# 24 modulation columns from the first pair of experts to the third mixer, and the norm of its queries behind the attention step

### What is the reference?

```python
def first_block(x, c, ...):
    cs = jax.nn.silu(c)
    for l in range(2):
        ada = cs @ ada_w[l] + ada_b[l]
        sh1, sc1, g1, sh2, sc2, g2 = jnp.split(ada[:, None, :], 6, axis=-1)
        h = rmsnorm(x, norm_mix_g[l]) * (1.0 + sc1) + sh1
        x = x + g1 * token_mixer(h, ...)
        h = rmsnorm(x, norm_ffn_g[l]) * (1.0 + sc2) + sh2
        f = swiglu(h, ...) if l == 0 else moe_swiglu(h, ...)   # 8 experts, D_FF_EXPERT 3584, top 2
        x = x + g2 * f

def token_mixer_2(h, ...):
    q_lat, kv_lat, k_rope, qkv_b, conv_in, gate_logits = split(h @ w_in)
    q_a = rms_norm(q_lat, mla_q_norm_g) @ w_uq
    q_nope = rms_norm(q_a[..., :64], mla_qn_nope_g)      # "the norm of its queries", n_qn in the kernel
    q_pe = apply_rope(rms_norm(q_a[..., 64:], mla_qn_rope_g), cos_a, sin_a)
    kv = rms_norm(kv_lat, mla_kv_norm_g) @ w_ukv
    k_nope = rms_norm(kv[..., :64], mla_kn_nope_g)
    o_a = causal_attention(q_full, k_full, v_a) @ w_mla_o    # lane L_ in the kernel
    o_b = moba_attention(q_b, k_b, qkv[2]) @ w_moba_o        # lane M in the kernel
    u = causal_depthwise_conv(glu_a * sigmoid(glu_g), conv_dw_w, conv_dw_b)   # 31 taps
    o_c = silu(layer_norm(u, ...)) @ w_conv_pw2 + b_conv_pw2
    g = sigmoid(gate_logits)
    return (g[0] * o_a + g[1] * o_b + g[2] * o_c) @ w_out

def second_block(x, c, ...):
    c_act = jax.nn.silu(c)
    for l in range(2):
        mod = c_act @ w_mod[l] + b_mod[l]
        sh1, sc1, g1, sh2, sc2, g2 = jnp.split(mod, 6, axis=-1)
        h = rms_norm(x, mix_norm_g[l]) * (1 + sc1) + sh1
        x = x + g1 * token_mixer_2(h, ...)
        h = rms_norm(x, ffn_norm_g[l]) * (1 + sc2) + sh2
        x = x + g2 * channel_mixer(h, ...)
```

### What does the change do?

The loop of the first pair loses its 24 columns, both the loads on GpSimd and the reductions on VectorE. The third mixer's plan gets them: one each in slots 2 to 5, and one in each of 20 of the slots 22 to 42. They are then reduced with the rows in `c_rows` as layer 3's are. In the plan of both mixers of the second block the finish of the query norm (n_fin of n_qn) goes from ahead of the attention step of slot 16 to behind it; its sum stays where it was.

```diff
--- before.py
+++ after.py
@@ -38,7 +38,6 @@
 SLOT = 4096
 MODS = 3
 EARLY_MODS = 24
-ROUND_MODS = (48 - EARLY_MODS) // 2
 ROUND_RING = 6
 GBANKS = 3
 NEG = -1.0e30
@@ -524,7 +523,7 @@
         mv[0]["mid"] = {4: [ph("n_sum", nm=n_mk), ph("n_turn", nm=n_mq)]}
         slots[12] += [ph("n_turn", nm=n_mk), ph("n_rope", nm=n_mk)]
         slots[14] += [ph("n_sq", nm=n_qn)]
-        slots[16] += [ph("n_sum", nm=n_qn), ph("n_sq", nm=n_qp), ph("n_fin", nm=n_qn)]
+        slots[16] += [ph("n_sum", nm=n_qn), ph("n_sq", nm=n_qp)]
         slots[17] += [ph("n_sq", nm=n_kn)]
         slots[19] += [ph("n_sum", nm=n_kn), ph("n_fin", nm=n_kn)]
         slots[20] += [ph("n_sum", nm=n_qp), ph("n_fin", nm=n_qp)]
@@ -536,12 +535,17 @@
             for part in (step, fin, give, take):
                 for ln, k in both:
                     slots[i] += part(ln, k)
+        slots[16] += [ph("n_fin", nm=n_qn)]
         taps = [ph("tap", layer=l, tap=i, need=[("conv_gate_used", u["g"]) for u in cg]) for i in range(CONV_W)]
         for i, n in ((6, 3), (7, 3), (8, 3), (9, 2), (11, 1), (12, 1), (20, 2), (21, 2), (22, 2), (23, 2),
                      (24, 2), (25, 2), (26, 2), (27, 2), (28, 2)):
             slots[i] += taps[:n]
             taps = taps[n:]
         assert not taps
+        if l == 0:
+            rest = adas(2, EARLY_MODS, 48)
+            for j, it in zip((2, 3, 4, 5) + tuple(22 + 22 * j // (len(rest) - 4) for j in range(len(rest) - 4)), rest):
+                slots[j].append(it)
         slots[29] += [ph("c_sub", tag=B, layer=l, after=[("a_copy", B + "m", 7)]), ph("n_sq", nm=n_ca)]
         slots[30] += [ph("n_sum", nm=n_ca), ph("n_fin", nm=n_ca)]
         mid = leave(f"b{l}f", o[:2], o[2:], 4, slots, len(units) - 3, L, f"{pre}_ffn_g", 24, "b")
@@ -836,8 +840,7 @@
         done = {"PE": tensor_done, "ACT": scalar_done, "DVE": vector_done}
         book.restart()
 
-        ring_open, mods_used = sem("ring_open"), sem("mods_used")
-        round_mod_loaded = [sem(f"round_mod{i}_loaded") for i in range(MODS)]
+        ring_open = sem("ring_open")
         tensor_round, scalar_round, vector_round = sem("tensor_round"), sem("scalar_round"), sem("vector_round")
         rounds = {"round_PE": tensor_round, "round_ACT": scalar_round, "round_DVE": vector_round}
         round_loaded = [sem(f"round_slot{i}_loaded") for i in range(ROUND_RING)]
@@ -2190,22 +2193,12 @@
 
             def pair(r, q):
 
-                def ada_column(n):
-
-                    j, each = n % ROUND_MODS, ROUND_MODS // MODS
-                    buf = mod_in[:, j % MODS, :]
-                    dve.wait_ge(round_mod_loaded[j % MODS],
-                                ((r.n * 2 + n // ROUND_MODS) * each + (j // MODS + 1)) * 16)
-                    V.tensor_tensor_reduce(out=buf, in0=buf, in1=c_rows[:, :], scale=1.0,
-                                           scalar=col("b0_mod_b", EARLY_MODS + n), op0=ALU.mult, op1=ALU.add,
-                                           accum_out=ada[:, 0, EARLY_MODS + n:EARLY_MODS + n + 1]).then_inc(mods_used, 1)
-
                 dve.wait_ge(tensor_round, r.at("r_weights", q))
                 if q:
                     dve.wait_ge(tensor_round, r.at("r_bank", bank_at[q - 1, "back", 3]))
                 for n in range(2):
                     V.tensor_copy(back[n], sbank(2)[:, n * T:(n + 1) * T]).then_inc(vector_round, r.step(("r_back", q)))
-                for at, (kind, i) in enumerate(pair_steps(q)):
+                for kind, i in pair_steps(q):
                     b, n = bank_at[q, kind, i], "wn".index(kind)
                     dve.wait_ge(scalar_round, r.at("r_silu", q, kind, i))
                     if kind == "w" and q == 0:
@@ -2217,8 +2210,6 @@
                             dve.wait_ge(tensor_round, r.at("r_turn", q, kind, i - 2))
                         V.tensor_tensor(hid_s[n][:, i % 2, :], up_s[n][:, i % 2, 0:P], psum[:, b % GBANKS, P:2 * P],
                                         ALU.mult).then_inc(vector_round, r.step(("r_evac", b)))
-                    if q == 0 and 3 <= at < 3 + 2 * ROUND_MODS:
-                        ada_column(at - 3)
                 if q + 1 < PAIRS:
                     add = lambda name, n: (vector_round, r.step(("r_" + name, q + 1, n)))
                     select(q + 1, add)
@@ -2253,7 +2244,7 @@
 
                 n, l, a = it["n"], it["layer"], it["a"]
                 buf = mod_in[:, n % MODS, :]
-                early = l == 2
+                early = l == 2 and it["a"] < EARLY_MODS
                 need(("silu_second",) if early else ("silu_rows", l // 2))
                 dve.wait_ge(mod_loaded[n % MODS], w.at("mod_in", n))
                 V.tensor_tensor_reduce(out=buf, in0=buf, in1=second_rows if early else c_rows[:, :],
@@ -2385,18 +2376,6 @@
                 last = max(it["n"] for it in before if it["kind"] == "ada")
                 pool.wait_ge(vector_done, w.at("ada", last))
                 pool.dma_start(c_rows[:, :], arrays["c_rows"][1:2].to_broadcast([P, D])).then_inc(rows_loaded, 16)
-                pool.wait_ge(vector_done, w.at("passes"))
-                n_passes = pool.value_load(passes[0:1, 0:1], min_val=1, max_val=3)
-                pool.wait_ge(round_loaded[0], 16)
-                with pool.Fori(0, n_passes) as p:
-                    with pool.Fori(0, 2) as e:
-                        seen = (p * 2 + e) * ROUND_MODS
-                        for j in range(ROUND_MODS):
-                            if j >= MODS:
-                                pool.wait_ge(mods_used, seen + (j - MODS + 1))
-                            pool.dma_start(mod_in[:, j % MODS, :], arrays["mods"][2, e * ROUND_MODS + (EARLY_MODS + j)]).then_inc(
-                                round_mod_loaded[j % MODS], 16)
-                        pool.wait_ge(mods_used, seen + ROUND_MODS)
             run(after)
 
 
```

### Where does the old version spend its time?

One profiled execution on the slowest core, in us unless ns is written; L12 is line 12 of the kernel. 1 busy time (PEld: TensorE's weight loads), 2 busy tenths in 40 slices (PEclk: granted clock), 3 DMA queues, 4 the chain that ended last, 5 costly groups with the idle time before them and its releaser, 6 DMA issues. The chain is left out here.

```text
span 2800.7 us, 45870 instructions
## 1 busy us (share of the span) xinstructions
PE 2738.4 (98%) x19569; PEld 2137.2 (76%) x19569; DVE 934.3 (33%) x2171; ACT 530.4 (19%) x1112; POOL 93.7 (3%) x181
## 2 busy tenths in 40 slices
PE   7999999999999899999999999999999999999999
PEld 6789988978887645556546548688988996889888
DVE  2654332376422201001001004664355235643330
ACT  3332100333210001100101103333122023331110
POOL 0000110000000000000000000000011000000000
PEclk9999999999999999999999999999999999999999
DMA  9536665555389997999999985332376543234432
GB/s 386 190 121 233 263 259 214 206 192 188 121 362 424 423 427 332 425 426 394 426 426 390 426 372 208 110 121 107 138 277 240 215 167 120 106 121 157 166 113 98
DMA packets 70329, 706.67 MB, mean 252 GB/s; under 512 B 7792, under 2 KB 8048, under 8 KB 31600
## 3 DMA queue, kind: packets, MB, share of 16 engines
q1 hardware_dynamic: 44640, 610.92, 54.3%
q0 software_dynamic: 25488, 92.81, 9.1%
HBM read 702.65 MB, written 1.05 MB: 251 GB/s over the span
## 5 line engine op out<-in xcount | busy, mean ns | idle before, releaser
L972 PE MATMUL psum<-hT,ring 128*128 128x256 f32 x4544 | 994.5, 380 | 1.4 <-DMA ring<-in_w_in 1.4
L972 PEld LDWEIGHTS psum<-hT,ring 128*128 128x128 f32 x4544 | 860.0, 190 | 123.2 <-ACT work L1571 2.0
L972 PE MATMUL psum<-work,ring 128*128 128x256 f32 x1624 | 353.3, 379 | 0.2 <-DVE hT L1828 0.2
L972 PEld LDWEIGHTS psum<-work,ring 128*128 128x128 f32 x1624 | 308.0, 190 | 43.1 <-issue 0.7
L1224 PE MATMUL psum<-ring,work 128*32 128x256 f32 x2880 | 186.5, 380 | 0.0
L2259 DVE CUSTOM_DVE_ANT_0 mod_in<-mod_in,c_rows,cols 128x1024 f32<-128x1024 f32 x128 | 160.1, 1278 | 42.9 <-DMA mod_in<-in_mods 42.8
L987 PE MATMUL psum<-hT,ring 128*128 128x128 f32 x1408 | 162.6, 277 | 3.0 <-DVE hT L1881 1.9
L2218 DVE TENSOR_TENSOR work<-work,psum 128x128 f32<-128x128 f32 x119 | 34.2, 287 | 388.4 <-ACT work L1610 386.1
L987 PEld LDWEIGHTS psum<-hT,ring 128*128 128x128 f32 x1408 | 160.8, 193 | 3.7 <-DVE hT L1881 2.0
L2380 POOL DMA_DIRECT2D mod_in<-in_mods x152 | 80.3, 529 | 2328.6 <-DVE ada L2259 2278.6
L1236 PE MATMUL psum<-ring,work 128*64 128x256 f32 x1280 | 147.0, 382 | 0.0
(11 more groups left out here) (255 smaller groups left out, 2557.1 us busy)
## 6 DMA issues: line engine op xcount, KB each, us to landing
ring<-in_m SPq DMA_DIRECT2D x112, 2048.0 KB, 17.6
work<-in_m SPq DMA_DIRECT2D x56, 2048.0 KB, 18.3
ring<-in_w_in SPq DMA_DIRECT2D x46, 2048.0 KB, 8.4
mod_in<-in_mods POOLq DMA_DIRECT2D x176, 512.0 KB, 6.3
ring<-in_up SPq DMA_DIRECT2D x22, 2048.0 KB, 7.7
ring<-in_f SPq DMA_DIRECT2D x11, 2048.0 KB, 8.7
ring<-in_down SPq DMA_DIRECT2D x16, 1408.0 KB, 7.2
ring<-in_w_o SPq DMA_DIRECT2D x8, 2048.0 KB, 8.0
```

The source lines that it names most:

```text
L972: last = mm(gbank(it["bank"])[:, j, :], wt[:, k, col0 + j * P:col0 + (j + 1) * P], rhs[:, k0 + k, :], start=(n == 0), stop=(n == total - 1))
```

### What were the times without the change?

| | |
|---|---|
| time, median of 3 runs | 2804.05 us (2802.96 to 2804.23) |
| profiled execution | 2802.55 us, span 2800.7 us, mean granted TensorE clock 0.992 |
| TensorE matmuls busy | 2738.4 us (98% of the span) |
| VectorE busy | 934.3 us (33%) |
| ScalarE busy | 530.4 us (19%) |
| one modulation column on VectorE | 1.28 us and 0.08 us for reading the sum |
| VectorE idle before each of the first pair's last reductions, until its column was loaded | 4.53 to 4.69 us |
| DMA, 840 to 980 us of the span | share 1.01, 424 GB/s |
| TensorE's waits, 700 to 1100 us | 7.7 us for L2218 (once), 4.3 us for ring and 4.3 us for work loaded by DMA |
| TensorE's waits, 1750 to 2200 us and again 2200 to 2540 us | 4.6 us for the attention's row minimum, L2006 (once in each) |

### What did the forecast say?

With TensorE 98% busy, only its waits and the slow stretches behind them could be won. 22.7 us in the first pair plus 13 in the two mixers made 36 us off, 2768 us, range 2759 to 2781.

### What happened to the run time?

Run time went down by 1.3%.

The kernel after took 2768.23 us (median of 4 runs, 2766.12 to 2769.39), the one before 2804.14 us beside it: ratio 0.9869, 95% interval 0.9852 to 0.9886, so 35.9 us faster.

A forecast was written before the change was run, and what follows sets the result against it.

The forecast's parts named there:

- Late weights and the wait at the end of the first pair: First pair of experts: 12.4 us lost to late weights, plus 6.9 of TensorE's 7.73 us wait behind the last reductions, won back.
- Clock behind the wait at the end: First pair, after the 7.73 us wait: granted clock 0.83 over 20 us, 3.4 us of work to win.
- TensorE would set the pace in the first pair, and later pairs give nothing back: Expert pairs: without the loads, two weight chunks need 9.9 us, under the 11.01 us step; later pairs have no waits.
- The norm: Both mixers of the second block: row-minimum wait and slow matmuls behind it, 8.3 us a mixer, counted as 6.5, 13 in all.
- the cut: Both second-block mixers: 8.3 us lowered to 6.5 each, as the key norm's sums soon want the later norm.
- The 24 reductions in the third mixer: Third mixer: 24 reductions of 1.36 us each fit VectorE's idle gaps; no price, at most 2 us.

### Why the prediction came out right, point by point

The forecast was 2768 us (2759 to 2781), the time 2768.23 us. The causes were as forecast, but the agreement is closer than the terms deserve, and that part is luck: the norm brought 3.0 us more than counted, the clock behind the end wait 1.4 us less, and 3.2 us were lost in two stretches that the forecast had at nothing. In the traces the gain was 34.1 us, where 35.7 had been added up.

**Main cause.** 12.6 MB of column loads were taken out of the first pair of experts, a phase in which the expert weights keep the DMA engines full (share 1.01, 424 GB/s). The pair took 251.28 us before the change and 229.67 after it, 21.6 of the 34.1 us. With these 24 loads put back into the first pair, and nothing else, the pair took 246.91 us instead of 229.67 and the kernel 2783.16 us instead of 2768.23; with the 24 reductions put back on data already in SBUF the pair took 229.67 us and the kernel 2769.14. So it was the DMA share (20.0% of the engines' time went to the columns, 80.5% to the weights), not VectorE's work. The Trainium skill's page "DMA: Bandwidth & Descriptors", section "Issuing engines are not separate DMA queues", says that DMAs issued by different engines run on the same 16 DMA engines and interleave; the two shares above, which fill the engines together, agree. With both loads and reductions, as in the kernel before, the pair took 4.4 us more than with the loads alone. There the reductions wait for their loads in front of an evacuation that TensorE needs: this wait and the lower clock behind it cost 7.06 + 1.99 us, while the weights come less late, 12.56 us instead of 17.2.

**Second cause.** The query norm's finish stood in VectorE's queue ahead of the attention's row minimum, and itself waited for ScalarE. VectorE in the kernel before, third mixer (the norm's first operation, then the row minimum that ended TensorE's wait of 4.62 us):

```profile
1810.24 1.23 DVE L1898 SCALAR_TENSOR_TENSOR work<-psum,work 128x1024 f32<-128x1024 f32 x1 [6.77 <-ACT work L1532]
...
1815.08 0.42 DVE L2006 CUSTOM_DVE_ANT_0 work<-psum,cons 128x256 f32<-128x256 f32 x1
```

With its place alone changed the kernel took 2788.44 us against 2804.92, 16.5 us off; in the traces 8.0 us in each of the two mixers. About 3.3 of each 8.0 us is matmuls behind the wait that ran at the lower clock (granted clock 0.50 from 1815 to 1820 us), an estimate from the starts in the two timelines. With the columns alone moved the kernel took 2786.43 us, 18.5 off. The two parts add: 35.0 us against 35.9 for both.

**Late weights and the wait at the end of the first pair** (12.4 + 6.9 us forecast): 12.56 and 7.06 us. The sum held, but treating them as two causes did not. With the loads put back alone, free to run ahead, late weights cost 17.2 us and TensorE's wait at the end was 0.68 us, as without the columns. In the kernel before the reductions held the loads back: the last was issued at 944.52 us instead of 923.10. What the loads had not yet taken from the weights came out as a wait of VectorE, and so of TensorE, at the end. With the norm alone moved, and the columns still in the first pair, the listed waits were 11.3 us for weights and 6.0 at the end instead of 8.6 and 7.7, and the pair took 251.37 us instead of 251.28. Nor is all of the 12.56 us waiting: in the kernel before the chunk behind a wait of 2.23 us for weights took 9.01 us instead of 7.31, so 1.7 us of it is the lower clock, which the forecast had counted only behind the last wait.

**Clock behind the wait at the end** (3.4 us forecast): 1.99 us. This term was mis-sized. The granted clock of 0.83 was a mean over the window from 960 to 980 us, and TensorE sat idle for the first 2.68 us of it. The clock was down already (0.55 from 960 to 961 us, 0.50 from 961 to 962.6), and a low clock costs nothing while no matmul runs. Half of 2.68 us, 1.3, taken off the 3.4 leaves 2.1.

**TensorE would set the pace in the first pair, and later pairs give nothing back** (9.9 us of transfer for two weight chunks under 11.01 us of matmuls): the first half held, every step of a wide and a narrow chunk took 11.01 us. The later pairs gave back 0.50 us; their listed waits for weights are 2.3 us instead of 1.9.

**The norm** (8.3 us in each mixer of the second block, cut to 6.5 because the key norm's sums want the late norm soon): the uncut number was near, 8.0 us measured. The step that failed is the cut. In the kernel after VectorE began the late norm at 1794.61 us and had read the shared PSUM bank by 1795.84; TensorE came to the key norm's sums at 1796.93 and did not wait. The only new wait is 0.38 us for a ScalarE evacuation, which now stands behind the norm's functions. These two lines of the kernel after (timeline of VectorE, slot 16, nothing left out between them) show the order: weights of the attention first, then the norm.

```profile
1791.63 0.62 DVE L2033 TENSOR_SCALAR work<-work,small 128x256 f32<-128x256 f32 x2
1794.61 1.23 DVE L1901 SCALAR_TENSOR_TENSOR work<-psum,work 128x1024 f32<-128x1024 f32 x1 [2.36 <-ACT work L1535]
```

**The 24 reductions in the third mixer** (no price, at most 2 us): no price. From the sums in slot 3 to the first residual evacuation, a stretch with 23 of the 24, the mixer took 1964.71 - 1704.93 = 259.78 us with them and 1983.90 - 1724.12 = 259.78 us in the kernel in which only the norm had moved. VectorE's idle time took them up; in the branch units behind the gates it fell from 1.85 us a unit to 0.65:

```profile
1938.60 1.28 DVE L2250 CUSTOM_DVE_ANT_0 mod_in<-mod_in,c_rows,cols 128x1024 f32<-128x1024 f32 x1
...
1940.53 0.88 DVE L1840 SCALAR_TENSOR_TENSOR work<-psum,cols,work 128x256 f32<-128x256 f32 x2 [0.65 <-PE psum L975]
```

**Not foreseen**: 1.55 us lost up to the first pair and 1.63 us at the start of the third mixer, both in stretches whose work is the same in the two kernels. The last section shows that such losses come and go from trace to trace, mostly with TensorE's clock, so they are not put down to the change.

### What carries over to other kernels?

Side loads belong in a stretch where the DMA engines have room, and the test is bytes over rate: here two weight chunks of 2 MB need 9.9 us of an 11.01 us step (an estimate at the measured 424 GB/s), so 512 KB more per chunk made weights late, while the third mixer, with DMA shares of 0.28 to 0.33 from 1750 to 1960 us of the kernel before, took the same loads for nothing. In an in-order queue, look at what stands ahead of the operation that the busiest engine waits for: one norm of 5 us moved behind it gave 8.0 us a mixer, some two fifths of them through the clock. When two waits have one source, price the source (bytes of one phase) and not each wait.

### What was not expected of the hardware?

How long TensorE runs at 1.2 GHz behind equal waits differs between traces by some 1.6 us. The same 128 matmuls at the start of the third mixer, behind the same wait of 1.87 us, took 14.95 us in the kernel before and in three of the experiments, and 16.58 us in the kernel after and with the columns alone moved:

```profile
1694.26 14.95 PE L987 MATMUL psum<-hT,ring 128*128 128x128 f32 x128 [1.87 <-DVE hT L1881]
```

```profile
1674.69 16.58 PE L990 MATMUL psum<-hT,ring 128*128 128x128 f32 x128 [1.87 <-DVE hT L1884]
```

The first is the kernel before, the second the kernel after. The window from 1675 to 1680 us of the slower one had a granted clock of 0.66, the window from 1695 to 1700 us of the faster one 1.00. The columns in the mixer are not the reason, since the kernels with extra loads or extra reductions in the first pair have them there too and took 14.95 us. The experts' start behaves so as well: 64 matmuls behind a wait of 4.2 us took 8.75 to 10.32 us over the six traces, and the first pair began between 787.63 and 792.96 us. No kernel was profiled twice, but the four timed runs of the kernel after differ in the same manner: 2766.12 us at a mean granted clock of 0.996, 2769.39 us at 0.994. So a difference of 2 to 3 us between the spans of two single profiles of this kernel says nothing on a change. The Trainium skill's page "TensorE: Matmul & The Clock Gate", section "What's actually happening", says that the number of slow matmuls at a kernel's start varies between runs of one kernel. These rows show such a spread behind waits in the middle of the span, over different kernels with the same work at this place.

Short waits, too, can bring the lower clock. With the loads put back alone, ten wide chunks in a row each waited 0.77 to 1.20 us for weights, and the next 2.25 us; its 64 matmuls took 9.01 us instead of 7.31, with a granted clock of 0.66 from 924 to 929 us. In the kernel with the norm alone moved a wait of 1.72 us was followed by the same 9.01 us (0.65 from 945.7 to 950 us), while one of 2.14 us was not: 7.38 us, and 1.00 from 920.4 to 925.
